# Hybrid encoder block on eight cores: VectorE makes the second parts of the weights by half pieces and takes out the merge gates, and the first inverse is built in five operations

## The edit

Five edits. (1) POOL makes the second part of sets 0, 1 and 5 only. Those of sets 2, 3 and 4 are made by DVE in cores 0, 1 and 2, in eight operations of 128x512 in each, at fixed places: piece 0 in levels 4 and 5, piece 1 around the last level, piece 2 in the last steps of the chain, piece 3 behind its end. (2) DVE takes the merge gates out of PSUM with their bias in one operation for each front (`gates_out`): front 0's at the start of core 0, the others' between the two last groups, at the end of cores 0, 1 and 2. ACT's copy and POOL's addition are gone. (3) The mask and the subtraction of the first inverse are two and three operations, eight before. (4) The waits that hung on ACT's copy or on POOL's addition hang on a semaphore `merged`. (5) POOL waits for set 4 before it makes set 5.

```diff
--- before.py
+++ after.py
@@ -96,6 +96,15 @@
                                ALU.subtract).then_inc(self.lo_made.sem, 1)
+
+    def low_half(self, dve, i, m, half):
+
+        count = self.pieces[m] // 2
+        at = slice(self.starts[m] + count * half, self.starts[m] + count * half + count)
+        dve.wait_ge(self.hi_made.sem, self.hi_made.after(m, i))
+        ins = dve.tensor_tensor(self.lo[:, at, :], self.raw[:, at, :], self.hi[:, at, :].bitcast(F32), ALU.subtract)
+        if half:
+            ins.then_inc(self.lo_made.sem, 1)
 
...
@@ -250,7 +259,6 @@
         merge_bias_in = sem("merge_bias_in")
-        merge_biased = sem("merge_biased")
         merge_gates = sem("merge_gates")
...
@@ -285,7 +293,8 @@
                                              "silu_q1", "square_q", "gate_rows", "gate", "silu_k1", "square_k1", "ln_k0", "raw_v0", "y_v0", "ln_k1",
-                                             "ln_q", "root_k", "root_q", "raw_v1", "y_v1", "decay", "silu_v0", "silu_v1", "merged"])
+                                             "ln_q", "root_k", "root_q", "raw_v1", "y_v1", "decay", "silu_v0", "silu_v1"])
+        merged = sem("merged")
         act_decay = Steps(sem("act_decay"), ["rate", "e", "ln", "inv", "egc", "elast", "beta"])
...
@@ -393,7 +402,7 @@
 
-            sp.wait_ge(merge_biased, 1)
+            sp.wait_ge(merged, PAIRS)
             sp.wait_ge(pool_asked.sem, pool_asked.after("masked"))
...
@@ -426,7 +435,8 @@
                     pool.tensor_tensor(decay[:, x], decay[:, x], causal, ALU.add).then_inc(done, 1)
-                w.low(pool, f + 1, (0, 1))
+                if f == 0:
+                    w.low(pool, 1, (0, 1))
                 pool.wait_ge(rows_in, 32 * (f + 1))
...
@@ -439,12 +449,9 @@
                     pool.tensor_copy(egl[:, f % 2, x], rows[:, x, 1, P - 1:TOK:P]).then_inc(done, 1)
-                if f == PAIRS - 1:
-                    pool.wait_ge(merge_bias_in, 32)
-                    pool.wait_ge(act_front.sem, act_front.after("merged", f))
-                    pool.tensor_tensor(gates[:], gates[:], merge_bias[:], ALU.add).then_inc(merge_biased, 1)
-                pool.wait_ge(dve_core.sem, dve_core.after("TT0_1", f))
-                w.low(pool, f + 1, (2, 3))
+                if f == 0:
+                    pool.wait_ge(dve_core.sem, dve_core.after("TT0_1"))
+                    w.low(pool, 1, (2, 3))
 
...
@@ -464,6 +471,7 @@
 
+                pool.wait_ge(w.lo_made.sem, w.lo_made.after(w.n - 1, PAIRS))
                 w.low(pool, PAIRS + 1, (0,))
...
@@ -564,9 +572,6 @@
                     silu("v", x, f, vT[:, x])
-                act.wait_ge(pe_front.sem, pe_front.after("m1", f))
-                at = slice(PART * (f % 2), PART * (f % 2) + PART)
-                act.copy(gates[:, f // 2, at], ps[:, F1, 0:PART]).then_inc(act_front.sem, 1)
 
...
@@ -699,7 +704,7 @@
                 if p + 1 == PAIRS:
-                    act.wait_ge(merge_biased, 1)
+                    act.wait_ge(merged, PAIRS)
                     act.activation(gates[:], gates[:], ACT.Sigmoid).then_inc(merge_gates, 1)
...
@@ -730,7 +735,7 @@
             def sums_o(p):
-                pe.wait_ge(act_front.sem, act_front.after("merged", p))
+                pe.wait_ge(merged, min(p + 2, PAIRS))
                 pe.sem_inc(passed, 1)
...
@@ -742,7 +747,7 @@
                          + ["v1"] * 3 + ["sums_q"] + ["v1"] * 5 + ["m0"] * 2 + ["m1"] * 2)
-                FREED = {"k0": ("raw_v1", -1), "q0": ("merged", -1), "q1": ("raw_q0", 0), "k1": ("raw_k0", 0), "v0": ("raw_k1", 0),
+                FREED = {"k0": ("raw_v1", -1), "q1": ("raw_q0", 0), "k1": ("raw_k0", 0), "v0": ("raw_k1", 0),
                          "sums_k0": ("gate", 0), "v1": ("raw_v0", 0), "sums_k1": ("ln_k0", 0), "sums_q": ("ln_k1", 0),
...
@@ -761,6 +766,9 @@
                         pe.wait_ge(act_front.sem, act_front.after(freed, f + turn))
+                    if name == "q0" and k == 0 and f:
+                        pe.wait_ge(merged, f)
+                        pe.sem_inc(passed, 1)
                     if name == "q0" and k == 0 and f >= 2:
...
@@ -1190,10 +1198,23 @@
 
+            def gates_out(f):
+                if f == 0:
+                    dve.wait_ge(merge_bias_in, 32)
+                dve.wait_ge(pe_front.sem, pe_front.after("m1", f))
+                at = slice(PART * (f % 2), PART * (f % 2) + PART)
+                dve.tensor_tensor(gates[:, f // 2, at], ps[:, F1, 0:PART], merge_bias[:, f // 2, at], ALU.add).then_inc(merged, 1)
+
             def core(p, f):
...
 
+                def split(m, half):
+                    if f is not None:
+                        if (f, m, half) == (1, 0, 0):
+                            dve.wait_ge(w.lo_made.sem, w.lo_made.after(w.n - 1, 1))
+                        w.low_half(dve, f + 1, m, half)
+
                 def pe(name):
...
@@ -1203,21 +1224,22 @@
 
+                if p == 0:
+                    gates_out(0)
                 dve.wait_ge(act_front.sem, act_front.after("decay", p))
...
                     dve.tensor_tensor(AT[:, x], four(wide[x]), decay[:, x], ALU.mult).then_inc(done, 1)
-                for x in X:
-                    own(f"A_{x}")
-                    for half in own_half:
-                        ins = dve.tensor_tensor(prod[half, x], AT[half, x, :, half],
-                                                masks[half, 0:1, :].to_broadcast([CH, NT, CH]), ALU.mult)
+                own("A_1")
+                for half in own_half:
+                    ins = dve.tensor_tensor(prod[half], AT[half, :, :, half],
+                                            masks[half, 0:1, :].unsqueeze(1).to_broadcast([CH, 2, NT, CH]), ALU.mult)
                     ins.then_inc(done, 1)
-                for x in X:
-                    own(f"A0_{x}")
-                    for half, swapped in zip(own_half, own_half[::-1] if x else own_half):
-                        ins = dve.tensor_tensor(TT[swapped, x], mask(EYE)[half], prod[half, x], ALU.subtract)
-                    ins.then_inc(done, 1)
+                own("A0_1")
+                for x, kept, made_in in ((0, slice(0, P), slice(0, P)), (1, FIRST, SECOND), (1, SECOND, FIRST)):
+                    ins = dve.tensor_tensor(TT[kept, x], mask(EYE)[made_in], prod[made_in, x], ALU.subtract)
+                    if made_in != SECOND:
+                        ins.then_inc(done, 1)
                 for x in X:
...
@@ -1235,6 +1257,8 @@
                     front.go((0, 0, 0, 1, 1, 1)[l])
+                    if l in (4, 5):
+                        split(0, l - 4)
                     pe(f"TxP{l}")
...
@@ -1263,10 +1287,12 @@
                 front.go(1)
+                split(1, 0)
                 for x in X:
...
                 front.go(2)
+                split(1, 1)
                 if f is None:
...
@@ -1278,6 +1304,8 @@
                         front.go((1, 1, 0)[c])
+                        if c == 0:
+                            split(2, 1)
                     pe(f"solved{c}")
...
@@ -1285,6 +1313,10 @@
                         band_inverse(3 - c)
+                    if c == 0 and f is not None:
+                        gates_out(f)
+                        split(3, 0)
+                        split(3, 1)
                     if c:
...
@@ -1299,6 +1331,8 @@
                         front.go((0, 1, 1, 0)[c])
+                        if c == 1:
+                            split(2, 0)
                 assert f is None or front.n == len(TAPS) + 2, front.n
```

## The computation

```python
def hybrid_layer(x, ...):
    h = rms_norm(x, norm_mix_w)
    z = h @ w_in
    qa, ka, va, qkv_b, a_b, beta_b, gate_b, merge_raw = jnp.split(z, IN_OFFSETS, axis=-1)
    o_a = chunk_band_attention(qa, ka, va, a_q_norm_w, a_k_norm_w, a_rel_bias)
    o_b = gated_deltanet(qkv_b, a_b, beta_b, gate_b, b_conv_w, b_a_log, b_dt_bias, b_norm_w)
    gates = jax.nn.sigmoid(merge_raw + b_merge).reshape(b, s, 2, D_MODEL)
    x = x + (gates[..., 0, :] * (o_a @ w_proj_a) + gates[..., 1, :] * (o_b @ w_proj_b)) @ w_out
    return x + peer_ffn(rms_norm(x, norm_ffn_w), ...)

# in the delta rule, per head and chunk: the inverse of a unit lower triangular matrix
a_mat = jnp.where(tri_strict, jnp.einsum('bhnid,bhnjd->bhnij', k_beta, k) * decay, 0.0)
t_mat = lax.linalg.triangular_solve(eye + a_mat, jnp.broadcast_to(eye, a_mat.shape), left_side=True, lower=True)
```

## Where the time went without the edit

| | us |
|---|---|
| median of 3 runs (lowest, highest) | 630.16 (628.31, 636.83) |
| the profiled execution | 632.06 |
| its span on the slowest core, 3 | 630.3 |
| spans of the eight cores | 617.9 to 630.3 |
| busy on core 3: PE, DVE, ACT, POOL | 456.2, 333.3, 167.9, 253.4 |

### One profiled run, no edit

One profiled execution on the slowest core, in us unless ns is written; L12 is line 12 of the kernel. 1 busy time (PEld: TensorE's weight loads), 2 busy tenths in 40 slices (PEclk: granted clock), 3 DMA queues, 4 the chain that ended last, 5 costly groups with the idle time before them and its releaser, 6 DMA issues. The chain is left out here.

```text
span 630.3 us, 10466 instructions; the slowest of 8 cores (617.9 to 630.3 us)
## 1 busy us (share of the span) xinstructions
PE 456.2 (72%) x4252; PEld 303.4 (48%) x4252; DVE 333.3 (53%) x718; ACT 167.9 (27%) x298; POOL 253.4 (40%) x219
## 2 busy tenths in 40 slices
PE   4678799999899989989999997861630070256336
PEld 1355587787678777868777745531100020011112
DVE  3793866657663775473332121385731483576336
ACT  3547511553046403562322320301100110100000
POOL 0530934132410541056441110076874474476740
PEclk9797999999799998999999999875855585597659
DMA  8633860447006720667402099789999999999994
GB/s 242 231 101 97 262 206 10 105 172 228 2 18 185 234 70 2 200 207 244 172 29 106 14 323 321 256 260 307 331 334 320 334 339 315 289 304 328 327 340 153
DMA packets 31727, 131.03 MB, mean 208 GB/s; under 512 B 4512, under 2 KB 5152, under 8 KB 27968
## 3 DMA queue, kind: packets, MB, share of 16 engines
q0 software_dynamic: 18432, 67.12, 32.4%
q1 hardware_dynamic: 13248, 63.25, 31.7%
HBM read 130.04 MB, written 0.31 MB: 207 GB/s over the span
## 5 line engine op out<-in xcount | busy, mean ns | idle before, releaser
L53 PE MATMUL ps<-h_lo,w_hi 128*128 128x512 f32 x192 | 91.4, 476 | 10.1 <-ACT mb_x L502 5.3
L97 POOL TENSOR_TENSOR w_lo<-late,w_hi 128x1024 fp32r<-128x1024 f32 x24 | 58.2, 2434 | 82.0 <-ACT w_hi L91 63.5
L55 PE MATMUL ps<-h_hi,w_hi 128*128 128x512 f32 x192 | 78.1, 407 | 0.0
L54 PE MATMUL ps<-h_hi,w_lo 128*128 128x512 f32 x192 | 77.6, 404 | 0.0
L1583 PE MATMUL ps<-out_w,pf_spread 128*64 128x512 f32 x128 | 35.5, 706 | 45.1 <-DVE pf_spread L1770 31.2
L1583 PE MATMUL ps<-pf_up_rest,pf_spread 128*64 128x512 f32 x72 | 21.1, 743 | 56.3 <-DVE pf_spread L1770 38.4
L1500 POOL DMA_INDIRECT query_w<-in_down,pf_index x32 | 34.9, 1090 | 45.2 <-DVE pf_rest L1727 36.0
L53 PEld LDWEIGHTS ps<-h_lo,w_hi 128*128 128x128 f32 x192 | 37.6, 196 | 27.3 <-issue 13.2
L1583 PEld LDWEIGHTS ps<-out_w,pf_spread 128*64 128x64 f32 x128 | 9.9, 159 | 69.1 <-DVE pf_spread L1770 32.9
L1759 DVE SCALAR_TENSOR_TENSOR pf_product<-late,pf_h_rows 128x1024 f32<-128x1024 f32 x32 | 38.5, 1236 | 7.6 <-issue 7.0
L55 PEld LDWEIGHTS ps<-h_hi,w_hi 128*128 128x128 f32 x192 | 37.5, 195 | 8.9
(11 more groups left out here) (282 smaller groups left out, 921.8 us busy)
## 6 DMA issues: line engine op xcount, KB each, us to landing
late<-in_w_small SPq DMA_DIRECT2D x18, 1024.0 KB, 10.0
late<-in_w_kv SPq DMA_DIRECT2D x24, 512.0 KB, 8.6
late<-in_w_proj SPq DMA_DIRECT2D x3, 2048.0 KB, 10.4
mb_squares<-rows_dram SPq DMA_DIRECT2D x8, 512.0 KB, 6.8
out_w<-in_w_out SPq DMA_DIRECT2D x2, 2048.0 KB, 13.2
query_w<-in_w_query SPq DMA_DIRECT2D x2, 2048.0 KB, 25.9
late<-in_w_query SPq DMA_DIRECT2D x2, 2048.0 KB, 18.3
mb_x<-in_xT SPq DMA_DIRECT2D x4, 512.0 KB, 7.3
```

The lines of the kernel that those rows point to most:

```text
L53: pe.matmul(out, w_hi, x_lo, start=first, stop=False)
L54: pe.matmul(out, w_lo, x_hi, start=False, stop=False)
L55: return pe.matmul(out, w_hi, x_hi, start=False, stop=last)
L97: pool.tensor_tensor(self.part(self.lo, m), self.part(self.raw, m), self.part(self.hi, m).bitcast(F32), ALU.subtract).then_inc(self.lo_mad ...
```

## On the chip

Faster: a run takes 1.1% less time than it did.

| | before | after |
|---|---|---|
| median of 4 runs, us (lowest to highest) | 630.25 (628.31 to 636.83) | 624.6 (624.09 to 657.89) |
| ratio, with its 95% interval | | 0.9893 (0.9852 to 0.9935) |
| profiled execution, us | 632.06 | 624.09 |
| slowest core of it, span | core 3, 630.3 | core 4, 622.2 |

The account below looks back on a forecast made before the run. TensorE's own work was taken to bound `mixers`. Terms summed to -9.6 us on core 3 (620.7) and -2.7 on core 6 (625.0, then slowest); with the step to the median, likeliest 624.5 us, range 616 to 632.

Parts of the forecast that it names:

- level 3: Level 3 of cores 1 and 2: without GpSimd's piece, TensorE's wait for `P` shrinks from 2.17 to about 0.2 us, -2.0.
- the mask may come earlier: GpSimd's decay subtraction and mask ahead of the level 3 tap: they may come earlier, but this decides nothing.
- the clock's fall behind it goes: Cores 1 and 2: TensorE's clock no longer falls to 0.50 behind the idle at level 3, 3.0 us less each.
- a half 0.68: VectorE, cores 0 to 2: each of 24 halves of 128x512 takes 0.68 us, 5.5 us per core.
- two halves around the last level: Last level, cores 0 to 2: two halves, 1.36 us, delay the first `solved`, costing 0.2, up to 0.4, in each.
- `TT0_1`, cores 1 and 2: Start of cores 1 and 2: `TT0_1` comes 0.2 to 1.0 us later, taken as +0.5 each.
- `TT0_1`, core 3: Start of core 3: TensorE's 2.02 us idle shrinks, -1.2 + 0.5 = -0.7 us.
- in it, the inverse -0.6 / the bias -1.2 / the halves +1.1: At `TT0_1`: fewer inverse operations -0.6 us, bias off GpSimd -1.2, `gates_out` and two halves ahead of `AT` +1.1.
- merge bias in time: Core 0: the merge bias lands near 74 us, before `gates_out` of front 0 needs it by 77.4, cover 3 us.
- slowest core not 3, but 6: Across the chip: core 3 falls to 620.7 us, so core 6, gaining only 2.7, becomes slowest at 625.0.
- rival B: Whole kernel: same time, 628 to 631 us; level 3's gain is lost as wait or clock fall moves elsewhere; chance 0.25.
- rival D: At `TT0_1`, cores 1 to 3: held-up halves make it 3.7 us later, the clock falls; slower, 641 us; chance 0.07.

## Afterwards

### Why the prediction came out right, point by point

| step, as predicted | measured |
|---|---|
| level 3: wait 2.17 to about 0.2, -2.0 | wait gone on all cores; 0.2 and 0.3 in the mean where only the piece moved |
| the mask may come earlier, which decides nothing | it came 2.5 us earlier; where it stayed, the two cores without a stall in stage 1 waited 0.7 and 1.0 |
| the clock's fall behind it goes, -3.0 in both cores | gone in stage 1 on all; in stage 2 it still fell on two of eight, behind another idle |
| a half 0.68 | 0.691, x24 |
| two halves around the last level: +0.2 in three cores | 0 to 0.1: no wait in TensorE's list; in core 0 the products behind the first `solved` come 0.04 to 0.12 later |
| `TT0_1`, cores 1 and 2: +0.5 | +0.36 |
| `TT0_1`, core 3: -0.7 | -0.87 (2.02 to 1.15) |
| in it, the inverse -0.6 / the bias -1.2 / the halves +1.1 | -0.76 / -1.1 / +0.84 to +0.99 |
| merge bias in time | VectorE never waited for it |
| slowest core not 3, but 6: 625.0; core 3 620.7 | core 4: 622.2; core 6 616.0, core 3 614.4 |
| median 624.5 | 624.6 |

The price of a half and its freedom from hold-ups stand in the group:

```profile
L105 DVE TENSOR_TENSOR w_lo<-late,w_hi 128x512 fp32r<-128x512 f32 x24 | 16.4, 691 | 0.0
```

The steps at level 3 and at `TT0_1` were right in kind and within 0.3 us in size. Their grounds are shown, but for the mask: the place of the piece by the run that moved it and nothing else, and at `TT0_1` the halves and the inverse by a run for each, the bias by the difference of two. The inverse saved more than forecast because the 0.2 us that the prediction put down for two waits for a forerunner were not there: the mask ends at 206.85 on core 4 and the subtraction starts at 206.89. The rule on which rival B stood (the Trainium skill, Perfetto Trace Analysis, section Optimizing Scalar/DVE Operations: moving work between the two engines might not help) applies here in part: moving the piece on the same engine gave 3.6 us by the stages, the whole change 5.3. What decided was what stood behind the held operation.

One reading of the prediction was right without its row showing it: that an operation with an input in PSUM is not held up. `P` at 165.25 started when GpSimd's piece had ended (164.77). The row that shows it is `TT` of level 2 on the same core, 0.69 us in the middle of the mask that runs from 159.84 to 162.41:

```profile
160.01 0.69 DVE L1247 TENSOR_TENSOR mb_TT<-mb_TT,ps 128x512 f32<-128x512 f32 x1 [0.21 <-PE ps L994]
```

For rival D the held operation mattered. In the new kernel VectorE's half is queued behind the key and goes first; it is GpSimd that is held:

```profile
196.17 1.59 POOL L443 TENSOR_TENSOR mb_kbT<-mb_squares 128x512 f32<-128x512 f32 x1 [36.89 <-DVE mb_squares L1191]
198.83 1.65 POOL L443 TENSOR_TENSOR mb_kbT<-mb_squares 128x512 f32<-128x512 f32 x1 [1.07 <-DVE mb_squares L1191]
```

`kbT` takes 1.59 and 1.65 where the second took 1.27, the taps behind it 2.80 where they took 2.41, and no half waited. That agrees with an exclusive port that the first to start keeps (the Trainium skill, SBUF — State Buffer, section SBUF: two separate sides), and the order of the two queues made VectorE the first.

Five steps missed. First, the clock's fall went with the cause I named, not altogether: on cores 2 and 4 it fell in stage 2 behind a stall of 2.05 and 2.21 us. The kernel before has such a stall (0.56 us in stage 1 of core 3, up to 2.2 on other cores), and I left it out of the sum. Second, the sum for core 6 was too small: from the first `TT0_1` to the end of `mixers` it gained 5.4 us (289.3 to 283.9, each the sum of its four stages), I had 2.2 (2.7 less the 0.5 that lies ahead of the first mark). Its stage 1 held a stall of 1.4 us, which I took as lasting and which was gone. Third, the +0.2 at the first `solved`: its slack of 0.88 all but sufficed. Fourth, the mask, which I said decides nothing. Fifth, the slowest core. On both cores that I had summed `mixers` gained more than forecast (core 3 from 294.9 to 284.5, 10.4 us, forecast 9.1 without the 0.5 that lies ahead of the first mark), and the slowest core gave part of it back: core 4 had the long stall, the clock's fall, and the longest part behind `mixers`, 250.9 us. That the median agrees to 0.1 us is the meeting of these errors, and luck: core 6 came out 9.0 us under its forecast and core 3 6.3. The mean of the eight spans fell by 7.5 us, from 624.7 to 617.2, the slowest by 8.1. Of the 7.5, 5.4 lie in the four stages and 2.2 ahead of the first mark (85.9 to 83.7), where I had 0.5. There TensorE's wait at `TT0_1` explains 0.6 (0.85 to 0.22 on most cores); the rest is open, and variants with the same start have the mark at 83.5 to 85.0.

The doubt that stood behind rival B, that a fall of the clock can move to another idle, was sound: it did on two cores of eight, and in the run with halves alone it did on six at `TT0_1`. Rival D's bound for it, an idle of about 2.1 us, did not hold: see the last section.

### What to carry to other kernels

Before moving work off an engine, look at what stands behind the operation that its piece holds up: one wait that moves a GpSimd operation with SBUF inputs out of VectorE's critical stretch gave 3.6 us by the stages, where the change, with twelve such operations moved to VectorE and two more edits, gave 5.3; with the two cheap edits it gave 7.8. Price a handoff by its terms (what is merged, what leaves, what is put ahead), for each can be measured alone: here -0.76, -1.1 and +0.89 from the runs of the parts, against -0.87 for the whole; and compare variants by marks inside the profile, over all cores, where a long unchanged part makes the time of the slowest core noisy. An idle that another would take the place of costs nothing until the other is gone, and removing it alone gains nothing.

### What the runs showed of the hardware that was not expected

TensorE stops for 0.3 to 3.3 us between two like matmuls without waiting for any semaphore that the profile shows. Its place moves with the count of instructions: with 64 more at the start, the stall of stage 2 stood exactly 64 instructions earlier in two kernels. But not every stall came along: the one in stage 2 of the changed kernel and those in stage 1 of the kernel before were gone, and stage 0 got one on four and five cores (1.0 us in the mean of the kernel before). Its length differs from core to core (0.6 to 2.2 us in one execution). That these are fetches of instructions that stand behind other transfers is a guess: later loads of weights did not bring it back in stage 1. What sets its length stays open.

The clock's fall is not decided by the length of the idle alone: behind the same 2.0 us at the start of core 3 it fell on one core of eight in the kernel before, on two in the same kernel shifted, and on four in the kernel with the later piece, behind 2.91 us on six of eight. It fell behind 1.66 us in the changed kernel's repeat, and did not behind a stall of 2.93 us in stage 1 of the run with gates and inverse (core 0).
